# PEER gather kernel: two of the last call's four token blocks computed densely from whole table tiles on TensorE

## The chip, the core and the metric

The kernel runs on one core of a Trainium2 chip. The metric is the device time of one execution in microseconds. Before the change three executions took 5939.8, 5945.11 and 5952.24 us; the median is 5945.11 us.

## What is computed

The program is two layers of a hybrid backbone over 512 latent and 256 context tokens with 1024 channels, all in float32. Only the second half of each layer, the PEER feed-forward network, matters here. For one block of 128 tokens it is, cut down from the reference:

```python
s = einsum('nhcd,ckd->nhck', q, keys)            # 8 heads, 2 halves, 128 keys
sv, si = top_k(s, 16)
cv, ci = top_k(sv[:, :, 0, :, None] + sv[:, :, 1, None, :], 16)
expert = i1 * 128 + i2                           # 16384 experts, 128 picks a token
gate = softmax(cv)
act = gelu(einsum('nd,nhkd->nhk', x, u[expert]))
y = einsum('nhk,nhkd->nd', gate * act, v[expert])
```

Each of the tables `peer_u` and `peer_v` has 16384 rows of 1024 floats for a layer (64 MiB). After the last layer the latent rows get a final RMSNorm.

## The kernel before

The file writes one program for each engine by hand. Generators yield at unit steps, and `side_by_side` runs a side generator (a PEER call) between the steps of a main one (the token mixer of another part), by costs measured in units. Semaphores tie the engines; `at(step)` is the semaphore value of a named step. SyncE (SP) loads the weights in the order of a written-out plan, a ring of four 1 MiB buffers.

There are three PEER calls: `PC0` for two context blocks, `PL0` for four latent blocks of layer 0 and `PL1` for four latent blocks of layer 1. `PL1` is the last; its first block runs beside the second half of the merge, the output projection and the query projection of layer 1 (`side_by_side("t1", tail(L1, 1), side, ROUTE + SLOTS, 1.0)`), and its other three have nothing beside them but the final norm.

For each block a call does this, on each engine:

- GpSimd (POOL), `gathers`, L3245: for each of the 128 slots `n` one indirect DMA gathers the `u` row of every token (128 rows of 4 KiB, 512 KiB) and one the `v` rows (`gather`, L3249, issued at L3257). `u` of block `it` and `v` of block `it - 1` alternate. A gather waits for the last reader of its buffer; `gather_tables` (L121) hands out 14 buffers, 8 of them for `u` and 6 for `v`.
- VectorE (DVE), `peer`, L2293: a dot product over 1024 channels for each slot (L2381), the routing of the next block in pieces between them (`top_keys` L2179, `candidates` L2200, `centre`, `pick_keys` L2231, `experts`, `gates` L2264), the product of gates and GELU (`weigh`, L2304), and at the end of a block the scaled sum (`scaled_sum`, L2351 and L2357).
- ScalarE (ACT), `peer`, L3047: the GELU of each head (L3055), the exponentials of the gates, and the spreading of the turned weights onto diagonals (L3063).
- TensorE (PE), `peer`, L1373: `v_sum` (L1376) adds one slot's gathered `v` rows, weighted, into two PSUM banks by four matmuls of 32 columns of weights and 256 of data, one for each strip of 32 columns of the array (L1385).

A block's sum is added to its residual rows `XS`, which go to `x_rows` in memory, and in the end all engines run the stage `("final", "final")`: SP loads the four blocks back, ACT squares them (L3208) and takes roots (L3210), DVE multiplies (L2478), SP stores.

Other lines that the prediction uses for their durations: L826 and L837 (input projections), L1342 (query projection, the same right-hand operand `H2T` that the change uses), L1359 (scores), L1314 (output projection), L787 (`turn`, a transpose on TensorE through the identity), L2239 and L2245 (parts of `pick_keys`), L3034 (a 512-column copy from a bank).

## Time and profile before

| what | value |
|---|---|
| median of three executions | 5945.11 us |
| span of the profiled execution | 5945.7 us |
| PE busy | 4042.4 us, 68% |
| DVE busy | 3201.6 us, 54% |
| POOL busy | 2759.1 us, 46% |
| ACT busy | 701.5 us, 12% |
| moved by DMA | 1739.12 MB, mean 293 GB/s |
| of it by indirect gathers (queue q0) | 1384.47 MB |

The profiled execution has no other time than its span listed; the span is 0.6 us above the median. "Busy" is the union of an engine's instructions. Matmuls are pipelined, so the mean duration of one (say 392 ns) is longer than the distance from one to the next, and busy time over count is what one costs in a stream. The granted clock is the share of TensorE's full speed that the throttle let through: 1.0 is 2.4 GHz and 0.5 is 1.2 GHz.

### The profile page before, as it was taken

The page shows a single profiled execution, that of the slowest core. Times are in us where ns is not written, and L with a number is a line of the kernel's source. Part 1 is how long each engine was busy: PE and PEld are TensorE (multiplying, and loading weights), DVE is VectorE, ACT ScalarE, POOL GpSimd, SP SyncE. Part 2 cuts the span into 40 slices and gives each one's busy share as a digit, 9 for nine tenths or more (in the row PEclk, how much of TensorE's full clock was granted, in tenths as well). Part 3 has the DMA queues.
Part 4 walks back from the last instruction along what each step waited for, and adds up shares of the span by engine and source line. Part 5 has one row for each costly group of instructions (what it writes and reads, how often), then busy time and mean ns, then how long its engine had stood idle before and what let it go on. Part 6 is the DMA issues. An engine that isn't in the chain of part 4 may idle for free. (4 is left out here: it accounts for less than half of the span.)

```text
span 5945.7 us, 63992 instructions
## 1 busy us (share of the span) xinstructions
PE 4042.4 (68%) x23448; PEld 2389.3 (40%) x23448; DVE 3201.6 (54%) x7529; ACT 701.5 (12%) x1476; POOL 2759.1 (46%) x2602
## 2 busy tenths in 40 slices
PE   7889776778998964554354568898988643334447
PEld 5677544335666851221021234557676400000001
DVE  5421798567615875656544307443268775664440
ACT  2310112114001011000000001233100100000000
POOL 0000243566432546777777640000015577777775
PEclk9999887789999986665565789999999755555555
DMA  7645575899886999999999981112459899999999
GB/s 271 203 166 163 192 231 185 286 337 327 307 302 235 382 333 344 382 369 396 359 393 406 389 323 45 52 48 83 147 199 372 328 403 377 403 374 401 409 405 374
DMA packets 623976, 1739.12 MB, mean 293 GB/s; under 512 B 83832, under 2 KB 182008, under 8 KB 622000
## 3 DMA queue, kind: packets, MB, share of 16 engines
q0 software_dynamic: 379904, 1384.47, 61.4%
q1 hardware_dynamic: 216880, 302.74, 15.4%
q10 hardware_dynamic: 26880, 47.84, 2.3%
q8 instruction: 186, 3.05, 0.2%
q14 instruction: 126, 1.03, 0.0%
HBM read 1706.96 MB, written 27.88 MB: 292 GB/s over the span
## 5 line engine op out<-in xcount | busy, mean ns | idle before, releaser
L3257 POOL DMA_INDIRECT arena<-in_peer_u,arena x1280 | 1422.2, 1111 | 2097.6 <-DVE arena L2271 956.4
L2381 DVE CUSTOM_DVE_ANT_0 arena<-arena 128x1024 f32<-128x1024 f32 x1280 | 1541.4, 1223 | 937.8 <-DMA arena<-in_peer_u,arena 925.6
L1385 PE MATMUL bank<-arena 128*32 128x256 f32 x10240 | 1160.5, 551 | 1289.8 <-DMA arena<-in_peer_v,arena 1285.5
L3257 POOL DMA_INDIRECT arena<-in_peer_v,arena x1280 | 1312.4, 1025 | 675.4 <-issue 328.4
L1385 PEld LDWEIGHTS bank<-arena 128*32 128x32 f32 x10240 | 256.5, 130 | 2150.6 <-DMA arena<-in_peer_v,arena 2020.3
L826 PE MATMUL bank<-arena 128*128 128x512 f32 (+1 forms) x1600 | 649.2, 560 | 24.0 <-DVE arena L1892 10.4
L1271 PE MATMUL bank<-arena 128*128 128x256 f32 x2560 | 579.6, 385 | 19.6 <-DVE arena L2220 12.2
L1271 PEld LDWEIGHTS bank<-arena 128*128 128x128 f32 x2560 | 487.6, 193 | 104.4 <-issue 32.1
L826 PEld LDWEIGHTS bank<-arena 128*128 128x128 f32 x1600 | 324.9, 210 | 296.5 <-issue 275.6
L1342 PE MATMUL bank<-arena 128*128 128x256 f32 x1280 | 295.2, 392 | 33.5 <-DVE arena L2142 21.3
L1286 PE MATMUL bank<-arena 128*128 128x256 f32 x1280 | 291.6, 386 | 12.5 <-DMA arena<-in_w_branch 5.7
L1342 PEld LDWEIGHTS bank<-arena 128*128 128x128 f32 x1280 | 249.8, 197 | 77.0 <-issue 41.5
L1286 PEld LDWEIGHTS bank<-arena 128*128 128x128 f32 x1280 | 244.2, 193 | 54.8 <-issue 10.9
L3055 ACT ACTIVATE arena<-arena 128x16 f32<-128x16 f32 x80 | 17.3, 216 | 1816.2 <-DVE arena L2381 1766.0
L787 PE MATMUL bank<-arena 128*128 128x128 f32 x408 | 91.6, 350 | 204.4 <-DVE arena L1575 100.9
L837 PE MATMUL bank<-arena 128*128 128x256 f32 (+1 forms) x960 | 220.7, 391 | 4.3 <-ACT arena L2760 4.3
L1668 DVE SCALAR_TENSOR_TENSOR arena<-arena 128x512 f32<-128x512 f32 (+1 forms) x360 | 214.2, 659 | 6.1 <-DVE arena L1668 0.4
L837 PEld LDWEIGHTS bank<-arena 128*128 128x128 f32 x960 | 183.7, 210 | 43.2 <-issue 18.4
L2126 DVE SCALAR_TENSOR_TENSOR arena<-arena,bank 128x512 f32<-128x512 f32 x60 | 41.2, 686 | 274.8 <-PE bank L1286 273.9
L1314 PE MATMUL bank<-arena 128*128 128x512 f32 x320 | 143.6, 606 | 47.1 <-issue 23.9
L3220 POOL DMA_DIRECT2D arena<-in_mod_w x20 | 14.9, 747 | 335.8 <-PE bank L874 307.3
L787 PEld LDWEIGHTS bank<-arena 128*128 128x128 f32 x408 | 62.3, 179 | 249.4 <-issue 132.8
(276 smaller groups left out, 3771.8 us busy)
## 6 DMA issues: line engine op xcount, KB each, us to landing
arena<-in_w_in SPq DMA_DIRECT2D x152, 1024.0 KB, 6.8
arena<-in_mod_w POOLq DMA_DIRECT2D x20, 2048.0 KB, 11.7
arena<-in_peer_wq SPq DMA_DIRECT2D x40, 1024.0 KB, 7.0
arena<-in_w_branch SPq DMA_DIRECT2D x30, 1024.0 KB, 6.1
arena<-in_w_out SPq DMA_DIRECT2D x20, 1024.0 KB, 7.7
arena<-in_peer_u,arena POOLq DMA_INDIRECT x1280
arena<-in_peer_v,arena POOLq DMA_INDIRECT x1280
arena<-in_w_branch SPq DMA_DIRECT2D x20, 512.0 KB, 9.7
```

Of the source, the lines that this page charges most:

```text
L787: return nc.tensor.transpose(dst, src, eye)
L826: i = mm(b[:, 0:p.n], w[:, k, m * P:(m + 1) * P], HTk(p)[:, k, :], start=(k == 0), stop=(k == KD - 1))
L837: i = mm(b[:, 0:n], HTk(p)[:, k, t * P:(t + 1) * P], w[:, k, c0:c0 + n], start=(k == 0), stop=(k == KD - 1))
L1271: i = mm(b[q][:, m * W:(m + 1) * W], w[:, k, (2 * q + m) * P:(2 * q + m + 1) * P], HTk(p)[:, e * QK + k, half], start=(e == m == k == 0), ...
L1286: i = mm(b[:, m * W:(m + 1) * W], w[:, k, (2 * q + m) * P:(2 * q + m + 1) * P], YS(p, i_)[:, k, half], start=(k == 0), stop=(k == BB - 1))
L1314: i = mm(b[:, :], ACC[:, e * QK + k, x % 2 * P:(x % 2 + 1) * P], w[:, k, :], start=(e == 0 and k == 0), stop=(e == 1 and k == QK - 1))
L1342: i = mm(open_[q][:, m * W:(m + 1) * W], w[:, k, (2 * q + m) * P:(2 * q + m + 1) * P], H2T[:, e * QK + k, :], start=(e == m == k == 0), st ...
L1385: i = mm(banks[6 + g // 2][32 * j:32 * j + 32, (g % 2) * W:(g % 2 + 1) * W], G["ws"][:, g, 32 * m:32 * m + 32], G["row"][ROW_BUFFER["v", i ...
L1668: v.scalar_tensor_tensor(y[:, m, :], cp[:, m, j:j + p.n], tap, y[:, m, :], ALU.mult, ALU.add)\
L2126: v.scalar_tensor_tensor(g, g, 1.0, b[:, :], ALU.add, ALU.mult).then_inc(*mn.step("read", ("branch", pn, f, j, i_, q)))
L2381: v.tensor_tensor_reduce(u, u, G["h2"][it % 2], 1.0, 0.0, ALU.mult, ALU.add, G["dots"][:, n:n + 1]).then_inc(*pr.step("dot", it, n))
L3257: fl.done(eng.indirect_dma_start(G["row"][x], None, table, bass.IndirectOffsetOnAxis(ids[:, n:n + 1], 0)), f"row_landed{x}", (kind + "_lan ...
```

## The change

The first two blocks of `PL1` (`it0`, `it1`) are gathered as before, in the order u, v, u, v, into rings of 8 and then 6 buffers. The last two (`d0`, `d1`, 256 tokens) are computed for all 16384 experts.

- SP loads 128 tiles of `u` and 128 of `v`, each 128 whole rows (512 KiB), into rings of `LANDING = 3` buffers.
- PE transposes each `u` tile (8 transposes), ACT copies it from two banks (`ut`), PE multiplies it with the 256 tokens (8 matmuls of 256 columns), and ACT writes the GELU into `w` (`gelu_d`). `w` holds 64 tiles, so the experts are done in two parts of 64.
- DVE builds one-hot matrices of the picked keys, 8 tokens at a time (`onehot`), PE multiplies them token by token into a matrix of gates (`gate_group`), and DVE multiplies `w` with it (`weighted`).
- PE adds `v` tiles by four matmuls of 512 columns each (`values`). In the second part the values of tile `s` stand between the steps of `u` tile `64 + s`.
- The routing of `d0` and `d1` is no longer spread between dot products. The `v_sum` of `it0` and `it1` is spread over the dense loops.
- The final norm moves from a stage of its own into `finals`; `d0` and `d1` are taken from PSUM directly.

`iota16` becomes `iota` with 128 columns. The core of the diff:

```diff
+        if call is PL1:
+            rows = [("u", call.first, n, n % 8, "dot") for n in range(SLOTS)]
+            order = [("v", call.first, "v_summed"), ("u", call.first + 1, "dot"), ("v", call.first + 1, "v_summed")]
+            rows += [(kind, i, n, (y * SLOTS + n) % 6, step) for y, (kind, i, step) in enumerate(order) for n in range(SLOTS)]
+            for kind, i, n, x, step in rows:
+                buffer[kind, i, n], before[kind, i, n] = x, reader.get(x)
+                reader[x] = (step, i, n)
+            continue
...
+DENSE = (PL1,)
+PART = KEYS // 2
+NT = 2 * P
+TOGETHER = 8
+GROUPS = NT // TOGETHER
+LANDING = 3
...
+        def dense_work():
+
+            wr = lambda x: WR[:, x * D:(x + 1) * D]
+            w0 = low1 - 2 * D
+            ids = HT.rearrange("p (k f t) -> p k f t", k=KD, f=2)[:, 0:3, 1, :]
+            return dict(ut=[wr(x).rearrange("p (k i) -> p k i", k=KD) for x in range(2)], u=[wr(2 + x) for x in range(LANDING)],
+                        v=[wr(2 + LANDING + x) for x in range(LANDING)], scores=WR[:, 5 * D:7 * D],
+                        w=arena[:, w0:w0 + PART * NT].rearrange("p (i n) -> p i n", i=PART), ids=ids,
+                        b=[SCO[:, x * D:(x + 1) * D].rearrange("p (n i) -> p n i", n=TOGETHER) for x in range(2)],
+                        a=[H2R[:, x * 512:(x + 1) * 512].rearrange("p (n i) -> p n i", n=TOGETHER) for x in range(2)])
...
+                def turned_u(a, e, b):
+
+                    if e == (1 if a > PART else 0):
+                        eng.wait_ge(*at("u_tile", a))
+                    for k in range(4):
+                        i = turn(b[:, k * P:(k + 1) * P], N["u"][a % LANDING][:, (4 * e + k) * P:(4 * e + k + 1) * P], ident)
+                    i.then_inc(*pr.step("u_turned", a, e))
+
+                def products(a):
+
+                    for e in range(2):
+                        eng.wait_ge(*at("ut", a, e))
+                    for k in range(KD):
+                        i = mm(banks[4][:, 0:NT], N["ut"][a % 2][:, k, :], H2T[:, k, :], start=(k == 0), stop=(k == KD - 1))
+                    i.then_inc(*pr.step("product", a))
+
+                def values(a, half):
+
+                    if half == 0:
+                        eng.wait_ge(*at("v_tile", a))
+                    for x in range(2):
+                        i = mm(banks[2 * x + half][:, :], N["w"][:, a % PART, x * P:(x + 1) * P],
+                               N["v"][a % LANDING][:, half * 512:half * 512 + 512], start=(a == 0), stop=(a == KEYS - 1))
+                    i.then_inc(*pr.step("v_used", a, half))
+
+                def gate_group(part, g):
+
+                    eng.wait_ge(*at("onehot", part, g))
+                    if g >= 2:
+                        eng.wait_ge(*at("weighted", part, g - 2))
+                    elif g == 0:
+                        eng.wait_ge(*at("gelu_d", part * PART + PART - 1))
+                    else:
+                        eng.wait_ge(*at("read", ("slotsT", d1) if part == 0 else ("wT", it1)))
+                    b = banks[4 + g % 2]
+                    for n in range(TOGETHER):
+                        i = mm(b[:, n * PART:(n + 1) * PART], N["b"][g % 2][:, n, :], N["a"][g % 2][:, n, :], start=True, stop=True)
+                    i.then_inc(*pr.step("gates_full", part, g))
...
+                for e in range(2):
+                    turned_u(0, e, banks[e])
+                for a in range(PART):
+                    if a + 1 < PART:
+                        for e in range(2):
+                            if a >= 1:
+                                eng.wait_ge(*at("ut", a - 1, e))
+                            turned_u(a + 1, e, banks[2 * ((a + 1) % 2) + e])
+                    if a >= 1:
+                        eng.wait_ge(*at("gelu_d", a - 1))
+                    products(a)
+                    summed(it0, v0, 1)
+                    if a == 30:
+                        turned_slots(d0)
+                    if a == 58:
+                        turned_slots(d1)
+                for g in range(GROUPS):
+                    gate_group(0, g)
+                    summed(it0, v0, 2)
+                eng.wait_ge(*at("weighted", 0, GROUPS - 1))
+                for e in range(2):
+                    turned_u(PART, e, banks[4 + e])
+                for half in range(2):
+                    values(0, half)
+                for s in range(PART):
+                    a = PART + s
+                    products(a)
+                    if s + 1 < PART:
+                        eng.wait_ge(*at("ut", a, 1))
+                        turned_u(a + 1, 1, banks[5])
+                        values(s + 1, 0)
+                        eng.wait_ge(*at("gelu_d", a))
+                        turned_u(a + 1, 0, banks[4])
+                        values(s + 1, 1)
+                turned(pr, ("wT", it1), G["w"], ("weighed", it1, HEADS - 1), P)
+                for g in range(GROUPS):
+                    gate_group(1, g)
+                    if g:
+                        summed(it1, v1, 3)
+                eng.wait_ge(*at("weighted", 1, GROUPS - 1))
+                for s in range(PART):
+                    for half in range(2):
+                        values(PART + s, half)
+                    summed(it1, v1, 1 if s % 3 else 0)
+                summed(it1, v1, SLOTS)
...
+                def routed(it, scores):
+
+                    eng.wait_ge(*at("scores_in", it))
+                    for h in range(HEADS):
+                        top_keys(pr, G, scores, h)
+                        candidates(pr, G, h)
+                    fl.mark(("searched", it), pr.sem)
+                    centre(pr, G, it)
+                    if it == d1:
+                        eng.wait_ge(*at("full", ("slotsT", d0)))
+                    for x in range(2):
+                        pick_keys(pr, G, x)
+                    gates(pr, G, it, slot_gates(G, it - d0))
+                    fl.mark(("routed", it), pr.sem)
+
+                def onehot(part, g):
+
+                    n0 = g * TOGETHER
+                    ids = lambda x, n: N["ids"][:, x, n0:n0 + TOGETHER].unsqueeze(2).to_broadcast([P, TOGETHER, n])
+                    keys = lambda i, n: const("iota")[:, i:i + n].unsqueeze(1).to_broadcast([P, TOGETHER, n])
+                    A, B = N["a"][g % 2], N["b"][g % 2]
+                    if n0 in (0, P):
+                        eng.wait_ge(*at("read", ("slotsT", d0 + n0 // P)))
+                    v.tensor_tensor(A, ids(0, PART), keys(part * PART, PART), ALU.is_equal).then_inc(*pr.step())
+                    v.tensor_tensor(B, ids(1, KEYS), keys(0, KEYS), ALU.is_equal).then_inc(*pr.step())
+                    eng.wait_ge(*pr.latest(1))
+                    v.tensor_tensor(A, A, ids(2, PART), ALU.mult).then_inc(*pr.step("onehot", part, g))
+
+                def weighted(part, g):
+
+                    if g == 0:
+                        eng.wait_ge(*at("gelu_d", part * PART + PART - 1))
+                    eng.wait_ge(*at("gates_full", part, g))
+                    w = N["w"][:, :, g * TOGETHER:(g + 1) * TOGETHER]
+                    v.tensor_tensor(w, w, banks[4 + g % 2][:, :].rearrange("p (n i) -> p i n", n=TOGETHER), ALU.mult)\
+                        .then_inc(*pr.step("weighted", part, g))
+
+                def gated(part):
+
+                    onehot(part, 0)
+                    for g in range(GROUPS):
+                        if g + 1 < GROUPS:
+                            onehot(part, g + 1)
+                        weighted(part, g)
+
+                routed(d0, SCO)
+                routed(d1, N["scores"])
+                gated(0)
+                scaled_sum(it0)
+                for s in range(PART):
+                    h, k = divmod(2 * s, TOPK)
+                    for n in (2 * s, 2 * s + 1):
+                        dot(it1, n)
+                    if h and k == 4:
+                        weigh(it1, h - 1)
+                weigh(it1, HEADS - 1)
+                gated(1)
+                finals(call, scaled_sum)
...
+                eng.wait_ge(*at("final_rows"))
+                normed(0)
+                scaled_sum(call.first + 1)
+                for x in (2, 3):
+                    added(x)
+                for x in (2, 3, 1):
+                    normed(x)
...
+                def ut(a, e, b):
+
+                    eng.wait_ge(*at("u_turned", a, e))
+                    act(N["ut"][a % 2][:, 4 * e:4 * e + 4, :], b[:, :].rearrange("p (k i) -> p k i", k=4), ACT.Copy)\
+                        .then_inc(*pr.step("ut", a, e))
+
+                def gelu_d(a):
+
+                    eng.wait_ge(*at("product", a))
+                    act(N["w"][:, a % PART, :], banks[4][:, 0:NT], ACT.Gelu).then_inc(*pr.step("gelu_d", a))
+
+                def slots(it):
+
+                    eng.wait_ge(*at("full", ("slotsT", it)))
+                    x = it - d0
+                    act(N["ids"][:, :, x * P:(x + 1) * P], banks[5][:, 0:3 * P].rearrange("p (k n) -> p k n", k=3), ACT.Copy)\
+                        .then_inc(*pr.step("read", ("slotsT", it)))
+
+                for e in range(2):
+                    ut(0, e, banks[e])
+                for a in range(PART):
+                    if a + 1 < PART:
+                        for e in range(2):
+                            ut(a + 1, e, banks[2 * ((a + 1) % 2) + e])
+                    gelu_d(a)
+                    if a in (22, 50):
+                        gate_exp(pr, G, d0 if a == 22 else d1)
+                    if a in (30, 58):
+                        slots(d0 if a == 30 else d1)
+                for e in range(2):
+                    ut(PART, e, banks[4 + e])
+                for s in range(PART):
+                    a = PART + s
+                    gelu_d(a)
+                    if s + 1 < PART:
+                        for e in (1, 0):
+                            ut(a + 1, e, banks[4 + e])
+                    h, k = divmod(2 * s, TOPK)
+                    if h and k == 0:
+                        gelu(it1, h - 1)
+                    if s == 4:
+                        x_out(it0)
+                    if s == 24:
+                        x_in(it1)
+                gelu(it1, HEADS - 1)
+                spread(it1)
...
+                    for kind, it in (("u", call.first), ("v", call.first), ("u", call.first + 1), ("v", call.first + 1)):
+                        eng.wait_ge(*at("idxu" if kind == "u" else "idxt", it))
+                        eng.sem_inc(fl.sem("gathers_allowed"), 1)
+                        for n in range(SLOTS):
+                            gather(kind, it, n)
+                    return
...
+            def tile(kind, a):
+
+                x = a % LANDING
+                if a >= LANDING:
+                    eng.wait_ge(*(at("u_turned", a - LANDING, 0 if a - LANDING > PART else 1) if kind == "u" else
+                                  at("v_used", a - LANDING, 1)))
+                elif kind == "v":
+                    eng.wait_ge(*at("searched", d1))
+                rows = PL1.l * EXPERTS + a * KEYS
+                dma(N[kind][x], ins["peer_" + kind][rows:rows + KEYS, :], f"{kind}_tile_loaded{x}", (kind + "_tile", a))
+
+            for a in range(PART + 1):
+                tile("u", a)
+            tile("v", 0)
+            for s in range(PART - 1):
+                tile("u", PART + 1 + s)
+                tile("v", s + 1)
+            for s in range(PART):
+                tile("v", PART + s)
```

## Rows read from the trace of the kernel before

**Rows 1.** The page's second part, 40 slices of 148.6 us each.
```profile
PEclk9999887789999986665565789999999755555555
DMA  7645575899886999999999981112459899999999
```
**Rows 2.** Stretches: us, busy (x instructions) PE, PEld, DVE, ACT, POOL, clock, DMA share, GB/s.
```profile
4649.00:4715.00 66.00, 65.51 (x321) 57.91 (x321) 48.98 (x89) 11.13 (x17) 35.85 (x28) 0.95 0.83 289
...
4716.00:5946.00 1230.00, 554.23 (x4102) 104.83 (x4102) 607.71 (x1289) 19.34 (x48) 921.69 (x895) 0.50 1.01 393
```
**Rows 3.** Who waited for whom, 4716 to 5946 us: total, times, longest.
```profile
PE bank L1385 <- DMA arena<-in_peer_v,arena: 654.2, 507, 4.2
...
DVE arena L2381 <- DMA arena<-in_peer_u,arena: 425.7, 301, 6.0
```
**Rows 4.** The timeline about the end: start, us, engine, line, operation.
```profile
5926.76 1.08 PE L1385 MATMUL bank<-arena 128*32 128x256 f32 x8 [0.18 <-DMA arena<-in_peer_v,arena]
5928.01 1.08 PE L1385 MATMUL bank<-arena 128*32 128x256 f32 x8 [0.17 <-DMA arena<-in_peer_v,arena]
...
5941.32 1.29 DVE L2478 SCALAR_TENSOR_TENSOR arena<-arena 128x1024 f32<-128x1024 f32 x1 [0.27 <-ACT arena L3210]
```
**Rows 5.** The timeline where the query projection ends.
```profile
4707.72 7.31 PE L1359 MATMUL bank<-arena 128*128 128x128 f32 x64
...
4715.07 0.60 ACT L3034 ACTIVATE arena<-bank 128x512 f32<-128x512 f32 x1 [0.30 <-PE bank L1359]
```
**Rows 6.** The timeline of a transpose group (8 transposes), after an idle stretch.
```profile
4636.92 1.94 PE L787 MATMUL bank<-arena 128*128 128x128 f32 x8 [12.72 <-DVE arena L2171]
```
**Rows 7.** Groups by line and shape, PE, 3550 to 4100 us: busy us, mean ns.
```profile
L787 PE MATMUL bank<-arena 128*128 128x128 f32 x80 | 16.3, 287 | 22.3 <-DVE arena L1732 19.8 <-ACT arena L2670 2.6
```
**Rows 8.** Groups by line and shape, 4590 to 4720 us.
```profile
L1342 PE MATMUL bank<-arena 128*128 128x256 f32 x256 | 58.4, 392 | 10.6 <-DVE arena L2142 10.6
```
**Rows 9.** The timeline of PE in an unbroken stretch of matmuls.
```profile
3583.49 13.98 PE L837 MATMUL bank<-arena 128*128 128x256 f32 x64
3597.30 13.90 PE L826 MATMUL bank<-arena 128*128 128x512 f32 x32
```
**Rows 10.** The timeline of PE, sums of gathered rows issued without a wait between them.
```profile
5760.01 3.66 PE L1385 MATMUL bank<-arena 128*32 128x256 f32 x32 [1.05 <-DVE arena L2351]
...
5765.17 0.64 PE L1385 MATMUL bank<-arena 128*32 128x256 f32 x8 [0.39 <-DMA arena<-in_peer_v,arena]
```
**Rows 11.** Groups by line and shape, 4716 to 5946 us, DVE.
```profile
L2239 DVE TENSOR_TENSOR arena<-arena 128x2048 f32<-128x2048 f32 x4 | 9.2, 2294 | 0.1
...
L2351 DVE TENSOR_TENSOR arena<-bank,arena 128x512 f32<-128x512 f32 x8 | 5.2, 687 | 148.4 <-PE bank L1385 148.4
...
L2357 DVE TENSOR_TENSOR arena<-arena 128x1024 f32<-128x1024 f32 x4 | 4.9, 1224 | 0.1
```
**Rows 12.** Groups by line and shape, ACT, whole span.
```profile
L3034 ACT ACTIVATE arena<-bank 128x512 f32<-128x512 f32 x40 | 23.8, 597 | 162.9 <-PE bank L1359 162.9
```
**Rows 13.** DMA issues, 4716 to 5946 us: KB each, us to landing.
```profile
arena<-x_rows SPq DMA_DIRECT2D x4, 512.0 KB, 6.6
```
**Rows 14.** DMA issues, 4400 to 4600 us, four loads under way beside gathers.
```profile
arena<-in_w_out SPq DMA_DIRECT2D x4, 1024.0 KB, 28.6
```
**Rows 15.** Stretches of 25 us, columns as in rows 2.
```profile
3650.00:3675.00 25.00, 15.48 (x75) 13.41 (x74) 24.04 (x44) 3.13 (x6) 0.00 (x0) 0.87 0.00 1
...
4550.00:4575.00 25.00, 20.32 (x84) 16.56 (x82) 20.76 (x52) 1.41 (x3) 11.09 (x11) 0.93 1.04 346
4575.00:4600.00 25.00, 5.86 (x11) 2.66 (x12) 18.92 (x46) 0.22 (x1) 13.40 (x12) 0.59 1.03 401
```
**Rows 16.** Groups by line and shape, PE, 2500 to 3300 us, granted clock mostly 0.5.
```profile
L826 PE MATMUL bank<-arena 128*128 128x256 f32 x64 | 29.3, 638 | 0.0
...
L787 PE MATMUL bank<-arena 128*128 128x128 f32 x24 | 8.3, 449 | 0.0
```

179 lines of the change are left out of this document (120 added, 59 removed).

## Prediction

> **What bounds the kernel now.** I read the slices of the page first. From slice 32 on the DMA engines are full and TensorE's granted clock is at its lower level [rows 1]. The stretches then show where this begins: up to 4715 us PE is busy with the query projection at clock 0.95, and from 4716 to 5946 us, 1230 us, it is busy for 554 us at 0.50, while the DMA share is 1.01 at 393 GB/s [rows 2]. The waits name the cause: PE waits 654.2 us for gathered `v` rows and DVE 425.7 us for `u` rows [rows 3]. At the end one slot's sum follows the other at 1.25 us, and each waited for its gather [rows 4]. So the last 1230 us are bound by 512 KiB for each slot at about 1.25 us. Only they can change: before them only the order of a few gathers does, since the first block's `u` gathers and dot products run beside the tail as before. The profiled span is 0.6 us above the median, so sums against the span need almost no correction.
>
> **What it does to DMA.** After 4716 us there remain `v` of the first block and `u` and `v` of the second, 384 gathers, and 256 tiles of the same size come in place of the other 512 gathers: 640 x 0.524 MB = 335 MB, which at 393 GB/s take 854 us. That is 376 us less than the stretch has now. Whether it shows hangs on PE, which must do all of this in the same time.
>
> **The work added to PE, at the higher clock.** The records need care: the query projection of half the tokens is 16 steps of 8 matmuls, 128, and the trace holds 256 records for them [rows 8]. A float32 matmul is two records, a transpose (L787) one.
> - Transposes: 128 tiles x 8 = 1024. Eight took 1.94 us from a standing start, 0.243 each [rows 6]; in 3550 to 4100 us 80 took 16.3 us busy, 0.204 each [rows 7]. I take 0.22: 225 us, bounds 209 to 248.
> - Products: 128 x 8 = 1024 matmuls of 256 columns. The query projection, with the same right-hand operand, took 58.4 / 128 = 0.456 us each [rows 8], an unbroken stretch 13.98 / 32 = 0.437 [rows 9]. I take 0.446: 457 us, bounds 447 to 467.
> - Values: 128 x 4 = 512 matmuls of 512 columns at 13.90 / 16 = 0.869 us [rows 9]: 445 us.
> - Gates: 2 x 32 x 8 = 512 matmuls with 128 columns of weights and 64 of data. The nearest row has 128 of both, 32 matmuls in 7.31 us, 0.228 each [rows 5]. If time went with the data it would be half, if with the weights the same. I take the same, as the weights are reloaded each time: 117 us, lower bound 58.
> - Sums of gathered rows: 256 slots. They took 1.08 us at the lower clock [rows 4], 3.66 / 4 = 0.92 where four stood ready and 0.64 alone at the higher clock [rows 10]. In a stream the end of one lies under the next; the columns alone would be 0.437 [rows 9]. I take 0.50: 128 us, bounds 112 to 164.
>
> Sum: 225 + 457 + 445 + 117 + 128 = 1372 us of PE alone, above the 1230 us that the stretch has now. PE is the new bound, and nothing that it does here can be put elsewhere.
>
> **Loop by loop, what is hidden and what is not.** PE cannot begin before the query projection ends at 4715.7 [rows 5] and the first tile has landed, 6.6 us for 512 KiB [rows 13], has been transposed and copied. Before, the first sums of the second half waited too. I put the start of its unbroken work at 4728.
> - First `u` loop, 64 tiles: 8 x 0.22 + 8 x 0.446 + 0.50 = 5.8 us each. ACT's two copies (0.60 each [rows 12]) and a GELU of 256 columns are under 2 us, and their products are needed one step later: hidden. DMA brings one tile and one gather in 5.8 us, less than half its rate: hidden. DVE routes both blocks without the dot products; its `gates` waits for exponentials that ACT issues only at tiles 22 and 50, and PE turns the slots at tiles 30 and 58, 46 us after each: hidden, though it holds DVE's queue, where nothing urgent stands behind it.
> - First gates, 32 groups: DVE does three operations of 512 elements (0.65 each) and one of 1024 (1.22) [rows 11], 3.2 us, PE 8 x 0.228 + 2 x 0.50 = 2.8. DVE bounds: 102 against 91, +11 us.
> - Second `u` loop with values, 64 steps: 1.76 + 3.57 + 3.48 = 8.8 us. Two tiles and two gathers, 2.1 MB, are 5.3 us of DMA. The 128 dot products are 2.5 us a step. Hidden.
> - Second gates: PE 1.8 + 3 x 0.50 = 3.3 us, but three gathers at 1.25 are 3.75 and only 6 buffers are filled beforehand: 93 x 1.25 = 116 against 105, +11 us.
> - Last values: 64 x 3.48 us with 35 sums between them, in PE's sum already. Three landing buffers of 512 KiB need 6.6 us from issue to landing [rows 13] and may take 3 x 3.75 - 3.5 = 7.7 us (3.75 is a step with its share of the sums): just enough.
> - Handing over at 192 tile steps, 0.1 us each as an estimate, 19 us (0 to 40); four turns between loops, each a chain of a copy, a one-hot set and a group, 10 us.
> - The end: the final norm of the last block took from 5929.1 to 5945.7, 17 us with its store [rows 4]. Now two blocks come straight from PSUM, without a trip through memory, but with additions: 17 us again.
>
> 4728 + 1372 + 11 + 11 + 19 + 10 + 17 = 6168 us, or 6170 on the median's scale: 225 us, 3.8%, slower. All low bounds together give about 6100; all high bounds, with tiles that land in 10 us in the last loop (+48 us), about 6310.
>
> **The clock.** All this is at the higher clock. Now, PE busy for 81% of 25 us is granted 0.93, 62% gives 0.87 and 23% gives 0.59 [rows 15]. The dense loops keep PE busy throughout, so the rows speak for 1.0. Only about a third of the first loop is transposes, for which no long row exists.
>
> The Trainium skill, "TensorE: Matmul & The Clock Gate", Part 4: PE-mode transpose, says that transposes do not bring the clock to its higher level. The rows show no transposes long enough to agree or not; if it decides, the first rival is what comes.
>
> **The rivals.**
> - *The clock falls in the transposing loops.* At the lower clock a record of 256 columns is 29.3 / 64 = 0.458 us and a transpose 8.3 / 24 = 0.346 [rows 16]. The first loop's step would be 7.3 + 2.8 + 1.08 = 11.2 us instead of 5.8, +345 us, so 6510; if a third of the steps are hit, 6280. For it: 1.8 us of transposes in every step. Against: matmuls fill the rest without a gap.
> - *Tiles come late.* With four loads of 1 MiB in flight beside gathers a landing took 28.6 us [rows 14]. Scaled to 1.5 MiB it is 10.7. A step of 5.8 us with three buffers bears 3 x 5.8 - 1.8 = 15.6 us. If landings stayed at 28.6, the step would be 10.1, +277 us in the first loop alone: 6445. Against: gathers go at a fifth of their present rate there.
> - *Faster: DMA stays the bound.* If PE's stream were cheaper than the records say (both records of a matmul running as one, say), the 854 us of DMA would set the end: 4728 + 854 + 17 = 5600. It decides once PE's sum falls below about 1150 us, 16% under mine; no row allows more than 5%.
>
> **How the numbers follow.** The forecast 0.79; the clock 0.11; late tiles 0.05; DMA as the bound 0.04. No difference (within 0.2%, about what a measurement of this kernel can tell) would need a cheaper PE that happens to end level: 0.01. Slower gets 0.95 and faster 0.04. The range, 6100 to 6340, holds the forecast and the milder half of the first rival.
>
> **What would show it.** In the profile after: clock near 1.0 and PE busy above 90% from 4728 us on; a first loop of some 370 us, gates of 102, a second loop of 565, gates of 116, last values of 240; DMA share below one half in the first loop. Transposes at 0.22 and products at 0.446 each. A PE that waits for `u` tiles, or a clock below 0.9 in the first loop, would prove the forecast wrong upwards; a DMA share near 1 in the second loop would prove it wrong downwards.

## The result, and the profile after

Four executions of the changed kernel took 6077.9 to 6088.66 us, median 6083.34; four of the kernel before on the same chip had a median of 5945.29. The ratio is 1.0231, interval 1.0217 to 1.0246: slower by 138 us, where 225 were forecast and 6100 was the low end of the range, so the measured time lies below it. In some kernels of the experiments one execution took over 1.5% longer than the fastest of the same kernel; it is named or lies in the range given, and ratios leave it out. The profiled execution has a span of 6083.8 us, so its phases explain the median.

The page first: PE by slice of 152 us, the granted clock, the DMA share, the two queues that carry the change, and the tile loads (KB each, median us to landing).

```profile
PE   7889767778999854544444778989896999999899
PEclk9999877889999976665555899999998999999899
DMA  7645565899887999999999931223498658877775
...
q0 software_dynamic: 306176, 1116.00, 49.3%
q1 hardware_dynamic: 253888, 437.55, 21.8%
...
arena<-in_peer_u SPq DMA_DIRECT2D x128, 512.0 KB, 4.1
arena<-in_peer_v SPq DMA_DIRECT2D x128, 512.0 KB, 4.6
```

Against [rows 1] the end has turned round: from slice 32 on PE is busy for over 80% at a high clock, and DMA is no longer full. A tile lands in 4.1 to 4.6 us beside gathers, less than the 6.6 of [rows 13].

The stretches that answer to [rows 2], one for each loop; columns as there.

```profile
4732.00:5056.00 324.00, 324.00 (x2040) 252.83 (x2040) 121.02 (x457) 98.81 (x197) 63.15 (x63) 0.99 0.62 216
5056.00:5154.00 98.00, 95.25 (x1008) 70.22 (x1008) 90.64 (x121) 0.00 (x0) 76.11 (x62) 1.00 0.90 319
5154.00:5656.00 502.00, 499.14 (x2070) 342.79 (x2070) 161.03 (x272) 102.07 (x201) 162.22 (x132) 1.00 0.75 273
5656.00:5816.00 160.00, 136.59 (x1230) 92.97 (x1230) 93.56 (x124) 0.00 (x0) 103.34 (x89) 0.82 0.82 287
5816.00:6070.00 254.00, 250.61 (x819) 101.89 (x819) 5.50 (x8) 2.63 (x4) 30.90 (x33) 0.99 0.68 215
```

These are the first `u` loop, the first gates, the second `u` loop with values, the second gates and the last values; 14 us of norm and store follow. PE has no gap in the first `u` loop, one of 2.9 us in all in the second (499.14 of 502), and the clock is at its higher level. Forecast were 371, 102, 565, 116 and 240 us. So the two `u` loops are 110 us shorter than forecast, and the second gates 44 us longer. These are two separate misses.

The timeline of PE at the start of the dense work (start, us, engine, line, operation, [wait before it]).

```profile
4725.17 1.94 PE L821 MATMUL bank<-arena 128*128 128x128 f32 x8 [6.69 <-DMA arena<-in_peer_u]
...
4737.39 0.64 PE L1419 MATMUL bank<-arena 128*32 128x256 f32 x8
4737.96 1.09 PE L821 MATMUL bank<-arena 128*128 128x128 f32 x8
4738.89 3.62 PE L1480 MATMUL bank<-arena 128*128 128x256 f32 x16
4742.44 0.64 PE L1419 MATMUL bank<-arena 128*32 128x256 f32 x8
4743.01 1.09 PE L821 MATMUL bank<-arena 128*128 128x128 f32 x8
```

The first line is the price that the forecast used: eight transposes in 1.94 us, after a wait of 6.69 us [rows 6 show the same]. In the running stream the same eight have a length of 1.09 us, and the next instruction starts after 0.93. A step is 4737.96 to 4743.01, 5.05 us: 0.93 transposes, 3.55 products (0.444 each), 0.57 sum.

The wait itself is not what costs. Short stretches over the two groups of 1.94 us, first in the kernel before (the group of [rows 6]), then in the kernel after, columns as above:

```profile
4636.00:4639.00 3.00, 1.94 (x8) 1.57 (x8) 3.00 (x6) 0.60 (x1) 0.00 (x0) 0.50 1.03 421
...
4725.00:4728.00 3.00, 1.94 (x8) 1.57 (x8) 0.00 (x0) 0.52 (x2) 0.00 (x0) 0.50 1.02 426
```

Both groups ran at a granted clock of 0.50, the stream runs at 1.00. The kernel before has pairs of transposes that keep the two apart: the timeline, then stretches over these pairs.

```profile
3687.22 0.41 PE L787 MATMUL bank<-arena 128*128 128x128 f32 x2 [3.19 <-DVE arena L1732]
...
3712.27 0.66 PE L787 MATMUL bank<-arena 128*128 128x128 f32 x2 [5.15 <-DVE arena L1732]
...
3687.00:3688.00 1.00, 0.78 (x4) 0.58 (x5) 0.83 (x4) 0.00 (x0) 0.00 (x0) 1.00 0.00 0
3712.00:3713.00 1.00, 0.73 (x3) 0.76 (x4) 0.12 (x1) 0.03 (x1) 0.00 (x0) 0.50 0.00 0
```

A pair takes 0.41 us after a wait of 3.19 us at the higher clock, against 0.38 for most pairs without a wait, and 0.66 at the lower clock.

The groups by line and shape from 4716 us on, PE (busy us, mean ns, idle before):

```profile
L1488 PE MATMUL bank<-arena 128*128 128x512 f32 x1024 | 472.9, 599 | 3.4 <-DMA arena<-in_peer_v 3.4
L1480 PE MATMUL bank<-arena 128*128 128x256 f32 x2048 | 465.2, 381 | 0.0
L1419 PE MATMUL bank<-arena 128*32 128x256 f32 x2048 | 165.3, 417 | 26.0 <-DMA arena<-in_peer_v,arena 25.4 <-issue 0.2
L821 PE MATMUL bank<-arena 128*128 128x128 f32 x1030 | 149.0, 278 | 9.7 <-DMA arena<-in_peer_u 9.7
L1503 PE MATMUL bank<-arena 128*128 128x64 f32 x1024 | 142.1, 298 | 2.2 <-DVE arena L2582 2.2
```

In this table a matmul of 512 or 256 columns is two records. Waiting for gathered `v` rows has gone from the 654.2 us of [rows 3] to 25.4 us.

The timeline of PE in the second gates, near its start and 80 us on:

```profile
5658.10 3.68 PE L1503 MATMUL bank<-arena 128*128 128x64 f32 x16 [0.17 <-DVE arena L2582]
5661.71 2.74 PE L1419 MATMUL bank<-arena 128*32 128x256 f32 x24
...
5740.64 2.00 PE L1503 MATMUL bank<-arena 128*128 128x64 f32 x16
...
5744.65 0.64 PE L1419 MATMUL bank<-arena 128*32 128x256 f32 x8 [0.62 <-DMA arena<-in_peer_v,arena]
```

Some groups of eight gate matmuls take 3.68 us and others 2.00; the granted clock of the whole stretch is 0.82. Where groups are short, sums wait for their gathers. Both are new: a low clock in places and late gathers in others.

### The profile page after: what moved, and what is told of

Read it like the earlier page. It is cut to its first block and busy times, and to the rows that moved or that the text cites. A ratio compares the mean times of both kernels' runs of the same rounds, so it can differ in the third digit from the quotient of the medians.

```text
span 6083.8 us, 69748 instructions
## 1 busy us (share of the span) xinstructions
PE 4798.3 (79%) x26522; PEld 3150.2 (52%) x26522; DVE 3078.8 (51%) x7251; ACT 891.3 (15%) x1844; POOL 2282.3 (38%) x2090
## 5 line engine op out<-in xcount | busy, mean ns | idle before, releaser
L3553 POOL DMA_INDIRECT arena<-in_peer_u,arena x1024 | 1163.4, 1136 | 2273.0 <-DVE arena L2418 955.8
L2526 DVE CUSTOM_DVE_ANT_0 arena<-arena 128x1024 f32<-128x1024 f32 x1024 | 1227.3, 1223 | 584.6 <-DMA arena<-in_peer_u,arena 576.5
L3553 POOL DMA_INDIRECT arena<-in_peer_v,arena x1024 | 1094.5, 1069 | 1060.2 <-PE bank L1419 515.4
L1419 PE MATMUL bank<-arena 128*32 128x256 f32 x8192 | 776.5, 479 | 657.2 <-DMA arena<-in_peer_v,arena 653.5
L1419 PEld LDWEIGHTS bank<-arena 128*32 128x32 f32 x8192 | 202.4, 122 | 1160.1 <-DMA arena<-in_peer_v,arena 972.3
L1305 PE MATMUL bank<-arena 128*128 128x256 f32 x2560 | 582.7, 387 | 21.4 <-DVE arena L2366 12.2
L1305 PEld LDWEIGHTS bank<-arena 128*128 128x128 f32 x2560 | 490.4, 194 | 106.6 <-issue 33.9
L860 PEld LDWEIGHTS bank<-arena 128*128 128x128 f32 x1600 | 323.0, 209 | 295.9 <-issue 276.2
L1488 PE MATMUL bank<-arena 128*128 128x512 f32 x1024 | 472.9, 599 | 3.4 <-DMA arena<-in_peer_v 3.4
L1480 PE MATMUL bank<-arena 128*128 128x256 f32 x2048 | 465.2, 381 | 0.0
L1480 PEld LDWEIGHTS bank<-arena 128*128 128x128 f32 x2048 | 386.0, 191 | 77.5 <-issue 30.6
L821 PE MATMUL bank<-arena 128*128 128x128 f32 x1438 | 240.5, 299 | 215.5 <-DVE arena L1721 102.9
L821 PEld LDWEIGHTS bank<-arena 128*128 128x128 f32 x1438 | 182.8, 153 | 327.1 <-issue 174.5
L1376 PE MATMUL bank<-arena 128*128 128x256 f32 x1280 | 293.1, 390 | 35.5 <-DVE arena L2288 21.3
L1320 PE MATMUL bank<-arena 128*128 128x256 f32 x1280 | 290.0, 384 | 9.8 <-ACT arena L3210 4.4
L1376 PEld LDWEIGHTS bank<-arena 128*128 128x128 f32 x1280 | 248.6, 196 | 78.0 <-issue 43.4
L1488 PEld LDWEIGHTS bank<-arena 128*128 128x128 f32 x1024 | 182.8, 191 | 186.8 <-issue 182.9
L1320 PEld LDWEIGHTS bank<-arena 128*128 128x128 f32 x1280 | 243.3, 192 | 51.3 <-issue 9.9
L871 PEld LDWEIGHTS bank<-arena 128*128 128x128 f32 x960 | 183.3, 210 | 42.4 <-issue 18.4
```

The source lines that it names most:

```text
L821: return nc.tensor.transpose(dst, src, eye)
L860: i = mm(b[:, 0:p.n], w[:, k, m * P:(m + 1) * P], HTk(p)[:, k, :], start=(k == 0), stop=(k == KD - 1))
L871: i = mm(b[:, 0:n], HTk(p)[:, k, t * P:(t + 1) * P], w[:, k, c0:c0 + n], start=(k == 0), stop=(k == KD - 1))
L1305: i = mm(b[q][:, m * W:(m + 1) * W], w[:, k, (2 * q + m) * P:(2 * q + m + 1) * P], HTk(p)[:, e * QK + k, half], start=(e == m == k == 0), ...
L1320: i = mm(b[:, m * W:(m + 1) * W], w[:, k, (2 * q + m) * P:(2 * q + m + 1) * P], YS(p, i_)[:, k, half], start=(k == 0), stop=(k == BB - 1))
L1376: i = mm(open_[q][:, m * W:(m + 1) * W], w[:, k, (2 * q + m) * P:(2 * q + m + 1) * P], H2T[:, e * QK + k, :], start=(e == m == k == 0), st ...
```

## The experiments

Phases are given in the order first `u` loop / first gates / second `u` loop / second gates / last values; after is 324 / 98 / 502 / 160 / 254. They are of the profiled execution, medians of all.

**1. What a transpose costs.** Each transpose of `u` is issued twice.

```diff
-                    for k in range(4):
+                    for k in list(range(4)) * 2:
```

> Every transpose of a u tile is issued twice (16 for each tile); nothing else changes. Theory A (a transpose in the running stream costs 0.117 us, as the step of 5.05 us in the trace after says): 1024 more transposes add 1024 x 0.117 = 119 us, to about 6203 us. Theory B (a transpose costs 0.22 as predicted, and something else came out cheaper): +225 us, about 6309. Theory C (DMA sets the loops): no change, 6083.

Measured: 6200.45 us (6179.91 to 6220.99), ratio 1.0428, interval 1.0377 to 1.048. The phases are 376 / 98 / 558 / 150 / 254: +52 and +56 us for 512 transposes each, 0.10 and 0.11 us; the medians are 117 us apart, 0.114 for each of 1024. The low price holds.

The same with `* 8`, so that transposes fill most of each step:

> Every transpose of a u tile is issued eight times, so that transposes are 7.4 of the 11.6 us of a first-loop step. If the clock stays at its higher level: 7168 more transposes at 0.117 us, +839 us, about 6920 us, with a granted clock near 1.0 in the first loop. If transposes let the clock fall, as a page of the skill has it: a granted clock well under 0.9 in the first loop, transposes at 0.22 to 0.24 us (as after a standing start), and +1600 us or more, 7700 and above.

Measured: 6856.14 us, one execution. The first `u` loop and one of its transposing groups:

```profile
4740.00:5441.00 701.00, 701.00 (x5512) 630.26 (x5510) 113.14 (x421) 105.99 (x197) 59.59 (x63) 1.00 0.31 98
```

```profile
4799.84 7.21 PE L821 MATMUL bank<-arena 128*128 128x128 f32 x64
```

The loops grew by 377 and 391 us for 3584 transposes each: 0.105 and 0.109. Transposes are 7.2 us of a step of 701 / 64 = 11.0 us, and the granted clock is 1.00.

**2. Is any of it DMA?** The tiles after the first three load only their first 512 columns; the rest of a buffer keeps old values, so this kernel leaves out half of the tables.

```diff
-                dma(N[kind][x], ins["peer_" + kind][rows:rows + KEYS, :], f"{kind}_tile_loaded{x}", (kind + "_tile", a))
+                n = D if a < LANDING else D // 2
+                dma(N[kind][x][:, 0:n], ins["peer_" + kind][rows:rows + KEYS, 0:n], f"{kind}_tile_loaded{x}", (kind + "_tile", a))
```

> Of every u and v tile but the first three only the first 512 of the 1024 columns are loaded, the rest of the buffer keeps old values: 64 MiB less DMA, all else the same. Theories A and B (TensorE sets the loops): no change, 6083 us within 10. Theory C (DMA sets them): up to 66 MB / 393 GB/s = 168 us less.

Measured: 6100.89 us (6072.58 to 6129.21), ratio 1.0261, interval 1.0198 to 1.0324. The phases are 324 / 146 / 504 / 157 / 251. The two `u` loops as stretches:

```profile
4732.00:5056.00 324.00, 324.00 (x2040) 252.68 (x2040) 122.07 (x464) 98.89 (x197) 62.13 (x63) 0.99 0.52 165
5202.00:5706.00 504.00, 501.20 (x2067) 343.92 (x2068) 160.42 (x272) 102.27 (x201) 160.25 (x130) 0.99 0.57 204
```

They moved 165 and 204 GB/s instead of 216 and 273 and took the same time within 2 us: DMA does not bind them. The first gates are 48 us longer than in after, at a clock of 0.63, so the profiled execution (6129.21 us) is not level with after although its loops are; experiments 5 to 7 go into that.

**3. The transposes taken away.** The kernel gets a copy of the table in which each tile of `u` stands transposed already, and multiplies by the landed tile. The copy is made before the launch, so its cost is in no time here. ACT's copies go too, and the products alternate between two banks.

```diff
-                    for e in range(2):
-                        eng.wait_ge(*at("ut", a, e))
+                    eng.wait_ge(*at("u_tile", a))
                     for k in range(KD):
-                        i = mm(banks[4][:, 0:NT], N["ut"][a % 2][:, k, :], H2T[:, k, :], start=(k == 0), stop=(k == KD - 1))
+                        i = mm(product_bank(banks, a)[:, 0:NT], N["u"][a % LANDING][:, k * P:(k + 1) * P], H2T[:, k, :], start=(k == 0), stop=(k == KD - 1))
...
```

> The u tiles come already transposed (a second copy of layer 1's u table, laid out so before the launch, is read by the tile loads); the 1024 transposes on TensorE and the 256 copies on ScalarE are gone, and products alternate between two banks. Theory A: 1024 x 0.117 = 119 us less, 5964 us, with first-loop steps of 4.1 us and second-loop steps of 6.85. Theory B: 225 us less, 5858. Theory C: no change. Rival to A: with 4.1 us steps three landing buffers no longer reach, and the first loop stays near 5 us a step.

Measured: 5970.16 us (5954.83 to 6005.31), ratio 1.0042, interval 1.0023 to 1.0062. The phases are 274 / 99 / 446 / 157 / 255: 50 and 56 us less, and 113 us by the medians, 0.11 for each of 1024. Its first loop:

```profile
4708.00:4983.00 275.00, 273.60 (x1546) 202.04 (x1546) 122.39 (x464) 31.31 (x72) 62.30 (x63) 0.99 0.83 260
```

PE is still the bound, now with a DMA share of 0.83.

**4. When DMA becomes the bound.** `H2T` and the transposed `u` are kept in bfloat16, so that a product is one record; sums stay in float32.

```diff
-            return dict(ut=[wr(x).rearrange("p (k i) -> p k i", k=KD) for x in range(2)], u=[wr(2 + x) for x in range(LANDING)],
+            low = lambda x: wr(x)[:, 0:D // 2].bitcast(BF16).rearrange("p (k i) -> p k i", k=KD)
+            high = [wr(x)[:, D // 2:D].bitcast(BF16).rearrange("p (k t) -> p k t", k=KD // 2) for x in range(2)]
+            return dict(ut=[low(x) for x in range(2)], h2b=high, u=[wr(2 + x) for x in range(LANDING)],
...
```

> The products of u tiles and tokens alone have their operands rounded to bfloat16 (by the copies that ScalarE makes anyway), so the result is a little less exact; all else is float32. A product of 256 columns should be one record of about 0.11 us instead of two: 3.55 us a tile become 0.9, 128 x 2.65 = 339 us less of TensorE's work. Theory A (TensorE is the bound by about 40% over DMA): the first loop falls to about 2.7 us a step and the second to about 5.4, where DMA takes over, about 5780 us. Theory C: no change.

Measured: 5804.32 us (5773.13 to 5828.3), ratio 0.9762, interval 0.9722 to 0.9802. The phases are 176 / 101 / 339 / 160 / 258. The two `u` loops, and the products' group:

```profile
4733.00:4909.00 176.00, 160.07 (x1528) 112.17 (x1527) 120.43 (x455) 98.94 (x198) 63.51 (x63) 0.99 1.01 381
...
5010.00:5349.00 339.00, 334.68 (x1557) 196.21 (x1557) 164.15 (x272) 102.16 (x201) 125.58 (x131) 1.00 1.02 403
```

```profile
L1485 PE MATMUL bank<-arena 128*128 128x256 bf16 x1024 | 133.6, 274 | 1.3 <-ACT arena L3395 1.3
```

The DMA share is 1.01 and 1.02, and 339 / 64 = 5.3 us a step is what the prediction gave for DMA there. The third rival's mechanism is real; float32 products keep it from deciding.

**5. The second gates: too many sums?** Two sums of gathered rows a group instead of three, the rest in the last loop.

```diff
-                        summed(it1, v1, 3)
+                        summed(it1, v1, 2)
...
-                    summed(it1, v1, 1 if s % 3 else 0)
-                summed(it1, v1, SLOTS)
+                    summed(it1, v1, 2)
```

> In the second gates two sums of gathered rows stand behind each group instead of three; the 31 taken out go into the last loop, two a step. If the six gather buffers bound the second gates (162 us in the trace after, 1.7 us for a gather): they fall to about 105 us, which VectorE sets, and the last loop grows by 31 x 0.77 = 24 us: 33 us less, 6050 us. If VectorE or the low clock there were the bound: no fall, and 24 us more, 6107.

Measured: 6108.81 us (6105.4 to 6154.9), ratio 1.0271, interval 1.0246 to 1.0295. That is slower than after: the first branch of the expectation fell, and its second, 6107 with the low clock or VectorE as the bound, came. The profiled execution is the slowest of the five (6154.9 us), with long first gates too. The phases are 324 / 155 / 503 / 163 / 269. The second gates, as a stretch and in the timeline:

```profile
5707.00:5870.00 163.00, 162.53 (x989) 122.29 (x989) 93.74 (x125) 0.00 (x0) 69.28 (x59) 0.53 0.57 183
```

```profile
5714.94 3.68 PE L1503 MATMUL bank<-arena 128*128 128x64 f32 x16
5718.55 1.94 PE L1419 MATMUL bank<-arena 128*32 128x256 f32 x16
```

No gather is waited for any more; PE is busy for 162.5 of 163 us, but at a granted clock of 0.53. With no sum at all in the second gates (3 a step in the last loop):

> No sums of gathered rows behind the second gates; all 93 move into the last loop, three a step. If the gather buffers bound the second gates: they fall from 162 to about 102 us (32 groups x 3.2 us of VectorE), and the last loop grows by 93 x 0.77 = 72 us if gathers at three a step keep up: +12 us, 6096 us, so that two a group is better than three or none. If VectorE or the clock bound them: still 162 us, and 6155.

Measured: 6110.6 us (6086.74 to 6134.45), ratio 1.0268, interval 1.0225 to 1.0312; phases 324 / 98 / 502 / 108 / 313.

```profile
5650.00:5758.00 108.00, 107.79 (x509) 107.79 (x510) 93.97 (x125) 0.00 (x0) 0.00 (x0) 0.51 0.00 1
```

256 gate matmuls alone keep PE busy for 107.79 of 108 us, 0.42 us each, at the lower clock. So neither the sums nor idle time of PE inside the gates is needed for a low clock there, and the sums only move to the last loop (+59 us).

Two sums together with transposed tiles:

> Both edits together: u tiles transposed before the launch, two sums a group in the second gates. If they add up (119 + 33 us less than 6083): 5931 us, 0.2% faster than the kernel before. If the tile loads or the gathers become the bound once TensorE is lighter: above 5945.

Measured: 5996.48 us (5938.97 to 6008.97), ratio 1.0061, interval 1.0032 to 1.0091; phases 274 / 99 / 446 / 170 / 271, the second gates at 0.50. The same miss again.

**6. Is it the entry?** PE stands still at the turn before the second gates. Here it waits there for a value that is ready, issues five products of 256 columns that nobody reads, and then enters the gates; two sums a group.

```diff
+                eng.wait_ge(*at("y_scaled", it0))
+                for _ in range(5):
+                    i = mm(banks[6][:, 0:NT], ident, H2T[:, 0, :], start=True, stop=True)
+                i.then_inc(*pr.step())
...
```

> Two sums a group in the second gates as before, but TensorE gets five needless products of 256 columns (into a bank that nothing reads then) in the 2 us in which it waits for the first one-hot set, and the first group too is followed by two sums. If the wait at the entry is what lets the clock fall, and the low clock (3.68 us a group of gates instead of 2.00) is what kept the second gates at 163 us: clock above 0.95 there, 100 us, 61 us less than 6106, about 6045. If the gates themselves cannot hold the clock: still about 160 us, 6106.

Measured: 6063.13 us (6046.46 to 6100.16), ratio 1.021, interval 1.0175 to 1.0245; phases 323 / 98 / 502 / 116 / 267, the second gates at clock 0.85; the expectation was 6045 or 6106. With three sums:

> The same filled entry with three sums a group, as in the change. At the higher clock TensorE needs 2.0 + 3 x 0.57 = 3.7 us a group, 118 us for all; six gather buffers at about 7 us from issue to use would allow 3.5 us, or 4.4 to 5.0 if the ring is what bound the trace after. Clock theory: second gates near 120 us, 40 us less, about 6043. Ring theory: 140 us or more, above 6063, with waits for gathered v rows in every group.

Measured: 6090.72 us (6076.99 to 6115.32), ratio 1.0252, interval 1.0226 to 1.0278; the second gates 158 us although the clock was 0.85 there too. So three sums have a cost of their own. The same entry with transposed tiles, and with bfloat16 products:

> Filled entry and two sums a group, with the u tiles transposed before the launch. Clock theory: 5970 - 60 + 15 = 5925 us, a ratio of 0.996 to the kernel before, the first float32 version below it. If the entry is not the cause: about 5995, as with two sums alone.

> Filled entry and two sums a group, with the product operands of the u tiles rounded to bfloat16. Clock theory: 5804 - 45 = about 5755 us. If not: about 5825.

Measured: 5982.09 us (5944.08 to 6059.05), ratio 1.0035, interval 1.0015 to 1.0056, both gates long (143 us at 0.64, 164 at 0.56); and for bfloat16 5780.81 us (5739.94 to 5830.84), ratio 0.9651, interval 0.9625 to 0.9676, second gates 164 us. The second gates of the first of them:

```profile
5583.00:5747.00 164.00, 160.39 (x1014) 120.03 (x1016) 93.57 (x125) 0.00 (x0) 77.74 (x62) 0.56 0.61 196
```

The same five products stood ahead of it as in the run with 116 us. The entry alone does not decide; my theory fell, and the next edit works inside the gates.

**7. A filler in each group.** One product of 256 columns ahead of the eight gate matmuls, which overwrite its bank; two sums a group, no entry filler.

```diff
                     b = banks[4 + g % 2]
+                    mm(b[:, 0:NT], ident, H2T[:, 0, :], start=True, stop=True)
...
```

> Every group of gates, in both gate stretches, gets one needless product of 256 columns ahead of it (into the bank that the gates then overwrite), and the second gates have two sums a group. TensorE's work at the higher clock is 0.44 + 2.00 + 1.15 = 3.6 us a group, 115 us a stretch. If groups of 64 columns are what lets the clock fall, the filler holds it: clock near 1.0 and 115 us in both stretches in every execution: 6083 + 17 - 45 + 15 = 6070 us, with little spread. If the fall has another cause: second gates at 163 us or more with the filler on top, about 6125, and a spread of 40 us as in the other kernels.

Measured: 6059.72 us (6053.11, 6059.25, 6060.2 and 6691.18), ratio 1.0186, interval 1.0163 to 1.0208. The phases are 324 / 107 / 502 / 115 / 267.

```profile
5655.00:5770.00 115.00, 114.93 (x1068) 89.95 (x1066) 93.11 (x123) 0.00 (x0) 82.49 (x61) 0.92 0.80 270
```

```profile
5683.92 0.70 PE L1502 MATMUL bank<-arena 128*128 128x256 f32 x2
5684.46 1.89 PE L1504 MATMUL bank<-arena 128*128 128x64 f32 x16
5686.28 1.12 PE L1419 MATMUL bank<-arena 128*32 128x256 f32 x16
```

With 0.54 us of useless work a group (9 us more in the first gates), the group takes 1.89 us instead of 3.68 and the clock is 0.92. With three sums a group instead:

> The change with the filler product ahead of every group of gates in both gate stretches, and three sums a group in the second gates as in the change. With the clock held at its higher level TensorE needs 0.4 + 1.9 + 3 x 0.57 = 4.0 us a group, 128 us for the second gates. If only the clock made them 160 us: near 130, total about 6060. If the six gather buffers do too: near 158 with waits for gathered v rows in every group and a clock of 0.85 or more, total about 6090.

Measured: 6076.7 us (6075.18 to 6078.23), ratio 1.0213, interval 1.0192 to 1.0234; phases 325 / 108 / 502 / 149 / 250.

```profile
5660.00:5810.00 150.00, 130.84 (x1296) 90.98 (x1296) 93.80 (x124) 0.00 (x0) 107.23 (x90) 0.97 0.86 305
```

```profile
5712.27 0.64 PE L1419 MATMUL bank<-arena 128*32 128x256 f32 x8 [0.77 <-DMA arena<-in_peer_v,arena]
```

The clock is 0.97 and the stretch is 149 us all the same: 93 sums at 1.6 us, many of them waiting for their gathers, with the DMA share at 0.86 and not at 1. One would suspect the six gather buffers, since a gather cannot be issued before the sum six ahead of it is done. The groups of POOL, which issues the gathers, say otherwise. The first is this kernel from 5675 to 5805 us, the second the kernel before from 5860 to 5912 us.

```profile
L3554 POOL DMA_INDIRECT arena<-in_peer_v,arena x83 | 100.5, 1211 | 31.6 <-issue 20.4 <-PE bank L1419 11.1
...
L3257 POOL DMA_INDIRECT arena<-in_peer_v,arena x41 | 38.4, 937 | 15.7 <-issue 13.0 <-PE bank L1385 2.8
```

Even without any wait some 0.30 us pass between two issues, in both kernels. With 0.30 for each of the 83, 25 us of the 31.6 are that, and at most 7 us in 130 are left for waits for a free buffer. POOL issues nearly without a pause, but an issue takes 1.21 us on average instead of 0.94. The timeline of DVE and POOL shows which ones are long:

```profile
5702.84 1.22 DVE L2581 TENSOR_TENSOR arena<-arena 128x1024 f32<-128x1024 f32 x1
5703.06 1.81 POOL L3554 DMA_INDIRECT arena<-in_peer_v,arena  x1 [0.30 <-issue]
...
5705.17 0.93 POOL L3554 DMA_INDIRECT arena<-in_peer_v,arena  x1 [0.30 <-issue]
```

Of the 83 issues 29 took more than 1.2 us, about one for each group, and every one of the 29 overlaps the 1024-element one-hot operation of DVE (L2581); of the 54 short ones 9 do. Three issues a group at 0.94 + 0.30 and one of them longer by about 0.85 are an estimate of 4.6 us, and 149 / 32 is 4.66. So the issuing of gathers on POOL, slowed beside DVE's one-hot sets, bounds this stretch. That DVE is what lengthens an issue rests on the overlap alone; no run changed it, and more buffers weren't tried.

**8. The best versions.** Transposed tiles, the filler in each group and two sums a group, all in float32:

> All float32 edits that helped: u tiles transposed before the launch, a filler product ahead of every group of gates, two sums a group in the second gates. If they add up (113 us for the transposes, 24 us for the gates, from 6083): about 5946 us, the kernel before within 0.3%. If tile loads or gathers interfere: 5970 or more.

Measured: 5943.28 us (5928.28 to 5949.88, 12 executions) against 5949.01 before, ratio 0.9988, interval 0.9978 to 0.9998; phases 273 / 106 / 446 / 114 / 268. Level with the kernel before.

Products, one-hot sets and weights of the gates in bfloat16, with the transposes on PE and two sums a group:

```diff
-                        b=[SCO[:, x * D:(x + 1) * D].rearrange("p (n i) -> p n i", n=TOGETHER) for x in range(2)],
-                        a=[H2R[:, x * 512:(x + 1) * 512].rearrange("p (n i) -> p n i", n=TOGETHER) for x in range(2)])
+                        b=[SCO[:, x * D:x * D + D // 2].bitcast(BF16).rearrange("p (n i) -> p n i", n=TOGETHER) for x in range(2)],
+                        a=[H2R[:, x * 512:x * 512 + 256].bitcast(BF16).rearrange("p (n i) -> p n i", n=TOGETHER) for x in range(2)])
```

> Beside the product operands the one-hot matrices and the gates in them are rounded to bfloat16, so that a gate matmul is one record instead of two; two sums a group in the second gates, no filler. Even at the lower clock a group should then take TensorE less than VectorE's 3.1 us (about 1.0 + 1.9 us), so both stretches stay near 100 us whatever the clock: 5780 - 60 + 15 = about 5740 us with little spread. If the stretches were not TensorE's at the lower clock: still 163 us, about 5800.

Measured: 5722.79 us (5717.58 to 5731.93), ratio 0.9621, interval 0.9604 to 0.9637: faster than both kernels, at the price of rounded products and gates.

```profile
5337.00:5436.00 99.00, 66.06 (x752) 23.44 (x752) 92.63 (x125) 0.00 (x0) 76.45 (x60) 0.72 0.88 307
```

```profile
5382.30 0.61 PE L1508 MATMUL bank<-arena 128*128 128x64 bf16 x8
```

The eight gate matmuls of a group are 0.61 us of PE, DVE is busy for 92.63 of 99 us and bounds the stretch, as the prediction had it for the first gates, and a clock of 0.72 costs nothing.

## Why the prediction was right and wrong

**The mechanism was right.** PE takes the place of DMA as the bound: it is busy for 324 of 324 and 499 of 502 us in the `u` loops, halved tiles change nothing there, and cheaper products hand the bound to DMA at the 5.3 us a step that had been worked out. The direction and its chance of 0.95 stand. The price of the third rival has a slip: with a PE sum of 1150 us the prediction's own terms give 5946 us, level with the kernel before, and not DMA as the bound. DMA takes over a loop only when PE's step falls below DMA's, and all of it only below some 854 us. The dense part took 6070 - 4725 = 1345.

**The step that failed is the price of a transpose**, "I take 0.22: 225 us, bounds 209 to 248". In the stream eight take 0.93 us, 0.117 each; doubled, multiplied by eight and removed they cost 0.10 to 0.11 each. 1024 at 0.11 are some 113 us: 112 less than forecast, and 96 under the lower bound. The 0.22 was taken between two rows, and neither prices a transpose in a stream at the higher clock. [rows 6] was put down to "a standing start" and used under the heading "at the higher clock", but that group ran at a granted clock of 0.50, as the profile after shows for its twin: 0.243 is the price at the lower level. [rows 7] are mostly pairs at the higher clock without a wait; a pair is 0.38 to 0.41 us long because one record takes some 0.27 us from start to end (287 ns on average in that row) and the second starts 0.11 after the first, so 0.204 charges half of that length to each, while in a stream only the 0.11 counts. The products were priced from an unbroken stream at the higher clock, and held. The lower bound could have been the length of one record there: a float32 matmul of 128 columns is two records and 0.228 us [rows 5], so one record is 0.114.

**Two terms were too small.** A sum takes 0.57 us in the first loop, not 0.50, and 4.20 - 3.43 = 0.77 in the last; 35 sums at 0.27 more are 9 of the 14 us by which that loop is longer than forecast. The second gates took 160 us instead of 116. The prediction bounded them by gathers at 1.25 us. Gathers came at 1.6, since POOL issued them more slowly beside DVE's one-hot sets (experiment 7), and part of the stretch ran at the lower clock (experiment 5); either alone makes about 150 to 163 us.

**The sum again, by phase**, against the forecast: start 3 us early; first loop, counted from 4725 us, 40 less; first gates 4 less; second loop 63 less; second gates 44 more; last values 14 more; end 3 less; the 29 us for handing over and turns did not appear, since PE finds each next instruction ready. Together -3 -40 -4 -63 +44 +14 -3 -29 = -84, and 6168 - 84 = 6084, the profiled span. Of these, 142 us are terms taken too high and 58 terms taken too low: the total came closer than its parts by their cancelling.

**The other terms held.** Products took 0.444 us (0.446 taken), values 3.43 / 4 = 0.86 (0.869), gate matmuls 2.00 / 8 = 0.25 at the higher clock (0.228), the first gates 98 us (102) and the end 14 (17). Tiles landed in under 5 us and PE waited 3.4 us in all for `v` tiles, so the second rival had no part.

**The first rival, the clock,** was put in the wrong place. With transposes in two thirds of each step the granted clock was 1.00. The Trainium skill, "TensorE: Matmul & The Clock Gate", Part 4: PE-mode transpose, says that transposes do not bring the clock up. The trace of experiment 1 does not bear that out beside a third of matmuls, with 1.00 over 701 us; a kernel of transposes alone was not run. Where the clock did fall was the gates: 3.68 us for a group instead of 2.00. The prediction priced these at the higher clock without a rival, though they are the smallest matmuls of the change.

**What stays open.** Why the granted clock falls in the gates of one profiled execution and not of another: the first gates took 98 to 108 us in most kernels and 143 to 155 in three, though no edit of those three touches them. The entry alone is excluded by experiment 6. A filler of 256 columns in every group went with high clocks in all three kernels that had it, which shows a remedy, not the cause. That DVE's one-hot sets lengthen the issue of a gather is read from the overlap of the two, not tried.

## What to carry to other kernels

Price an operation that will run in an unbroken stream from a row inside an unbroken stream, and look up the granted clock of that very row: the same eight transposes were 1.94 us at a clock of 0.50 and 0.93 in the stream at 1.00, and with 1024 of them the wrong price came to some 110 us. Where a row of that kind is missing, let the bound be the length of one record of the same columns. Long runs of small float32 matmuls deserve a second price at the lower clock, however busy PE is; one wider product in each group, or bfloat16 operands, bought the difference back here. And moving work from a full DMA to a free PE pays only while PE's sum stays below DMA's stretch: here a tail of 1230 us that DMA set was exchanged for one of 1368, of which PE sets 1345. And when gathers come late while DMA is not full, look at the engine that issues them before blaming the buffers.

## What the runs showed of the hardware that was not expected

- A float32 transpose of 128 x 128 is one record and 0.10 to 0.117 us in a stream at the higher clock, 0.243 at the lower; a float32 matmul of as many columns is two, 0.228 us.
- PE busy for 107.79 of 108 us with matmuls of 64 columns was granted a clock of 0.51: a busy PE did not keep the clock up.
- A single product of 256 columns for every eight gate matmuls went with a clock of 0.92 to 0.97 in the second gates.
- The issue of a 512 KiB gather took POOL 0.94 us plus 0.30 to the next one where DVE was idle, and 1.21 us on average beside DVE's one-hot sets, so gathers came every 1.6 us with the DMA share at 0.86, against 1.25 in [rows 4].
